# Per-tile handovers between the blocks of a two-layer decoder, and a 128-column middle matmul in the attention's values

## The chip, the cores and the metric

The kernel runs on one core of one Trainium2 chip. The metric is the device time of one execution in microseconds (us); lower is better. TensorE does matmuls and transposes, VectorE (DVE), ScalarE (ACT) and GpSimd (POOL) do the elementwise work, and SyncE (SP) issues most of the DMA transfers. TensorE's clock, as the profiler grants it, has two levels in these traces, 1.2 and 2.4 GHz; the profile gives it as a share of 2.4 GHz.

## The reference

Two layers on a residual stream x of 256 tokens by 1024 columns. Each layer adds a mixer and a feed-forward block, both normalised before and after:

```python
def reference(x, positions, w_in, ...):
    for l in range(DEPTH):                                  # DEPTH = 2
        h = _rmsnorm(x, g_pre_mix[l])
        m = _hybrid_mixer(h, positions, w_in[l], ..., w_o[l])
        x = x + _rmsnorm(m, g_post_mix[l])
        h = _rmsnorm(x, g_pre_ffn[l])
        f = _swiglu(h, ...) if l % 2 == 0 else _moe(h, ...)
        x = x + _rmsnorm(f, g_post_ffn[l])
    return x

def _hybrid_mixer(h, ...):
    proj = h @ w_in                                         # columns cut into three groups of heads
    o_a = sliding-window attention, 4 heads
    o_b = latent attention, 4 heads
    o_c = compressed + selected + windowed attention, 8 heads, gated
    mixed = concatenate([_rmsnorm(o_a), _rmsnorm(o_b), _rmsnorm(o_c)])
    return mixed @ w_o

def _swiglu(h, wg, wu, wd):                                 # dense: 4096 hidden columns
    return (silu(h @ wg) * (h @ wu)) @ wd

def _moe(h, w_router, w_gate, w_up, w_down):                # 8 experts of 3584, two per token
    top_v, top_i = top_k(h @ w_router, 2)
    return sum over e of combine[:, e] * _swiglu(h, w_gate[e], w_up[e], w_down[e])
```

Everything is float32.

## The kernel before

**Tiles and the three products.** The 256 tokens are two tiles of 128 (NT = 2). A float32 product is made of three matmuls in the format fp32r: each operand is split into a rounded part (hi) and a rest (lo), and `passes` (L689 to L691) adds hi·hi, hi·lo and lo·hi in PSUM. Weights come as pieces of 1 MB (128 partitions by 2048 words) that SP loads into a ring `raw` of six slots. For each piece ScalarE makes w_hi (`split`, L1167) and VectorE w_lo = raw - w_hi (`rest`, L1491), in three slots each; TensorE gives a slot back with `piece_used`. Activations are split in the same way: h_hi and h_lo (a block's normalised input), mix_hi and mix_lo (the heads' output), pt_hi and pt_lo (attention weights), act_hi and act_lo (hidden columns), hg_hi and hg_lo (an expert's gathered rows).

**The order of work.** Layer 0's mixer, layer 0's dense feed-forward (a loop over eight chunks of 512 hidden columns), layer 1's mixer, routing, eight experts, the end. Each engine has its own instruction stream in program order; the streams meet in semaphores.

**A handover** leads from one block's last matmul to the next block's first. For each tile in turn: ScalarE squares and sums the block's result (L1159), POOL makes the reciprocal root (`to_rstd`, L631 and the line after), VectorE multiplies it by rstd and g_post (in `post_norm`) and adds it to x. Then `pre_norm`: square, rstd, and VectorE's x·rstd·g_in (L1521), which needs the load of g_in. TensorE transposes the rows (`turn_h`, L704), ScalarE copies them as h_hi (`split_rows`), VectorE makes h_lo (`rest_rows`, L1500). In the kernel before, ScalarE squares both tiles only after the block's last matmul for both, and TensorE begins the next block when both tiles' four halves of h are there (`h_ready` = 4).

**The mixer.** `project` makes the latents (L689 with 256 columns) and the heads' inputs. `attention` runs 24 jobs (heads) as a pipeline: scores (L893, L897), exponentials, transposes of the weights (L910), values (L930 to L932). A values group has three matmuls: pt_hi with v over 128 columns (hi half to the head's own 64 columns, lo half 256 columns further on), pt_hi with v's lo half onto the head's own 64 columns (L931), and pt_lo with v over 128 columns (L932). Near the start of the attention L943 multiplies the compressed branch's weights by its values (four matmuls of 256 columns); L770 makes the latent heads' queries in the projection (four matmuls of 384 columns). Both are plain float32 and leave two records each. `output_projection` multiplies the mixed rows by four pieces of w_o, both tiles for each half piece; VectorE's `rest_mixed` makes mix_lo_ab (L1508) for the first two pieces, after the last group of heads is written out (`group_out(5)`).

**Dense and experts.** `hidden` makes gate and up columns (L993 hi parts, L1000 lo part), the products are transposed (L1019), `down` multiplies them by the down pieces (L1033, L1041). `route` makes the logits with TensorE, VectorE copies them (L1882) and finds the two experts and each token's slot, POOL scatters the rows to `slots_in` in DRAM, and SP loads each expert's rows, which TensorE transposes (`turn_gathered`, L1089). At the end POOL gathers each token's two expert rows from `slots_out` (L675, four gathers, all on one semaphore `y_back`), and VectorE weights, sums and normalises them.

**SP's queue.** SP issues its loads in one order. `gpre_load(1)`, the load of g_pre_ffn into g_in (L511), stands behind `up_pieces(DENSE_AT + 4, 0, dg, 1)`, whose slots come free with the w_lo of earlier pieces, and behind `w1_load(1)`, two loads of layer 1's compression weights.

The functions that the change touches:

## Time and profile before

| what | value |
|---|---|
| three runs | 1713.94, 1714.52, 1736.94 us; median 1714.52 us |
| profiled execution | 1715.0 us, its span 1713.1 us, 20865 instructions |
| TensorE (PE) busy, its weight loads (PEld) | 1586.2 us (93% of the span), 1347.6 us (79%) |
| VectorE, ScalarE, GpSimd busy | 1226.7 us (72%), 1008.7 us (59%), 45.9 us (3%) |
| busy tenths of TensorE in 40 slices | `6998799999979999399999999999999999999993` |
| granted clock in tenths, same slices | `9998899999989957599999999999999999999996` |
| chain that ended last, by engine | PE 87%, DVE 6%, ACT 2%, DMA 2%, issue 1%, POOL 1% |

A slice is 42.8 us. A busy TensorE counts a matmul from its start to its modelled end, so the busy share says nothing of the rate at which it works. The profiled execution lies 0.5 us above the median of the runs.

### The profile page before, as it was taken

What the parts mean: (1) busy time and instruction counts of PE and PEld (TensorE: products, weight loads), DVE (VectorE), ACT (ScalarE), POOL (GpSimd) and SP (SyncE); (2) the same over time, 40 slices, a digit from 0 to 9 for tenths busy, and PEclk for the clock granted to TensorE, in tenths of its full rate; (3) what the DMA queues carried; (4) which work ended last, traced back from release to release, by engine and by line L of the source; (5) the groups of instructions that cost most, each with busy time, mean ns of one, the idle gap of its engine ahead of it and who ended that gap; (6) DMA issues with size and microseconds to landing.
All of it is one profiled execution on the core that took longest, in us unless ns stands there. A gap on an engine that the chain in (4) does not pass through costs nothing.

```text
span 1713.1 us, 20865 instructions
## 1 busy us (share of the span) xinstructions
PE 1586.2 (93%) x7928; PEld 1347.6 (79%) x7928; DVE 1226.7 (72%) x1060; ACT 1008.7 (59%) x978; POOL 45.9 (3%) x77
## 2 busy tenths in 40 slices
PE   6998799999979999399999999999999999999993
PEld 6887678888768897278888888888888888888882
DVE  4756444444447553468888888898888888888983
ACT  4445444344344442267777777777777777777771
POOL 0010100000010000200000000000000000000001
PEclk9998899999989957599999999999999999999996
DMA  9664555555543011379999999999999999999992
GB/s 306 220 222 148 184 172 196 175 193 196 165 123 124 26 50 37 114 282 379 366 374 393 371 381 392 360 392 389 367 393 375 378 387 372 378 393 366 379 349 87
DMA packets 208358, 469.10 MB, mean 274 GB/s; under 512 B 11440, under 2 KB 34672, under 8 KB 208112
## 3 DMA queue, kind: packets, MB, share of 16 engines
q1 hardware_dynamic: 204192, 446.56, 72.5%
q0 software_dynamic: 1536, 16.78, 2.8%
q10 hardware_dynamic: 2576, 5.05, 0.8%
q8 instruction: 33, 0.54, 0.1%
q14 instruction: 21, 0.17, 0.0%
HBM read 461.02 MB, written 19.92 MB: 281 GB/s over the span
## 4 chain that ended last, share of the span: by engine, by line
PE 87%; DVE 6%; ACT 2%; DMA 2%; issue 1%; POOL 1%; POOLq 0%; SPq 0%; ACTq 0%; DVEq 0%
PE ps L993 30%; PE ps L1033 15%; PE ps L1000 15%; PE ps L1041 8%; PE ps L689 3%; PE ps L690 3%; PE ps L691 3%; PE ps L1019 2%; PE ps L932 1%; DVE w_lo L1491 1%; PE ps L897 1%; ACT w_hi L1167 1%; PE ps L930 1%; PE ps L781 1%; PE ps L910 1%
## 5 line engine op out<-in xcount | busy, mean ns | idle before, releaser
L1491 DVE TENSOR_TENSOR w_lo<-raw,w_hi 128x2048 fp32r<-128x2048 f32 x410 | 935.9, 2288 | 271.6 <-ACT w_hi L1167 270.6
L1167 ACT ACTIVATE w_hi<-raw 128x2048 fp32r<-128x2048 f32 x410 | 783.4, 1914 | 360.2 <-PE ps L1000 227.8
L993 PE MATMUL ps<-w_hi,hg_hi 128*128 128x512 f32 x896 | 355.2, 396 | 1.4 <-DVE hg_lo L1934 1.4
L993 PE MATMUL ps<-w_hi,hg_lo 128*128 128x512 f32 x896 | 350.3, 391 | 0.0
L1000 PE MATMUL ps<-w_lo,hg_hi 128*128 128x512 f32 x896 | 240.5, 390 | 0.0
L993 PEld LDWEIGHTS ps<-w_hi,hg_hi 128*128 128x128 f32 x896 | 169.0, 189 | 35.5 <-DVE hg_lo L1934 1.8
L1000 PEld LDWEIGHTS ps<-w_lo,hg_hi 128*128 128x128 f32 x896 | 168.8, 188 | 35.8
L993 PEld LDWEIGHTS ps<-w_hi,hg_lo 128*128 128x128 f32 x896 | 169.0, 189 | 33.8
L1033 PE MATMUL ps<-w_hi,act_hi 128*128 128x512 f32 x576 | 179.2, 392 | 4.2 <-DVE act_lo L1831 4.2
L1033 PE MATMUL ps<-w_hi,act_lo 128*128 128x512 f32 x576 | 178.3, 391 | 0.0
L1041 PE MATMUL ps<-w_lo,act_hi 128*128 128x512 f32 x576 | 151.9, 390 | 0.1
L1033 PEld LDWEIGHTS ps<-w_hi,act_hi 128*128 128x128 f32 x576 | 107.9, 189 | 26.7 <-DVE act_lo L1831 4.7
L1033 PEld LDWEIGHTS ps<-w_hi,act_lo 128*128 128x128 f32 x576 | 108.7, 189 | 22.9
L1041 PEld LDWEIGHTS ps<-w_lo,act_hi 128*128 128x128 f32 x576 | 108.1, 188 | 23.2 <-DVE w_lo L1491 0.8
L993 PE MATMUL ps<-w_hi,h_hi 128*128 128x512 f32 x256 | 100.4, 392 | 1.4 <-DVE h_lo L1500 1.4
L993 PE MATMUL ps<-w_hi,h_lo 128*128 128x512 f32 x256 | 99.7, 389 | 0.0
L1361 ACT ACTIVATE act_hi<-ps 128x512 fp32r<-128x512 f32 (+1 forms) x64 | 41.7, 652 | 91.4 <-PE ps L1019 91.4
L1831 DVE TENSOR_TENSOR act_lo<-ps,act_hi 128x512 fp32r<-128x512 f32 (+1 forms) x64 | 48.1, 752 | 22.1 <-ACT act_hi L1361 21.9
L1000 PE MATMUL ps<-w_lo,h_hi 128*128 128x512 f32 x256 | 63.2, 389 | 0.0
L993 PEld LDWEIGHTS ps<-w_hi,h_hi 128*128 128x128 f32 x256 | 48.1, 188 | 11.5 <-DVE h_lo L1500 1.8
L1000 PEld LDWEIGHTS ps<-w_lo,h_hi 128*128 128x128 f32 x256 | 48.1, 188 | 10.0
L993 PEld LDWEIGHTS ps<-w_hi,h_lo 128*128 128x128 f32 x256 | 48.1, 188 | 9.7
(265 smaller groups left out, 1777.9 us busy)
## 6 DMA issues: line engine op xcount, KB each, us to landing
raw<-in_moe_w_gate_dram SPq DMA_DIRECT2D x112, 1024.0 KB, 7.6
raw<-in_moe_w_up_dram SPq DMA_DIRECT2D x112, 1024.0 KB, 7.0
raw<-in_moe_w_down_dram SPq DMA_DIRECT2D x112, 1024.0 KB, 7.1
raw<-in_w_in_dram SPq DMA_DIRECT2D x16, 1024.0 KB, 7.3
raw<-in_ffn_w_gate_dram SPq DMA_DIRECT2D x16, 1024.0 KB, 5.0
raw<-in_ffn_w_up_dram SPq DMA_DIRECT2D x16, 1024.0 KB, 5.1
raw<-in_ffn_w_down_dram SPq DMA_DIRECT2D x16, 1024.0 KB, 5.0
raw<-in_w_o_dram SPq DMA_DIRECT2D x8, 1024.0 KB, 7.7
```

The lines of the kernel that those rows point to most:

```text
L689: pe.matmul(out, lhs[0], rhs[0], start=start, stop=False, skip_group_check=True)
L690: pe.matmul(out, lhs[0], rhs[1], start=False, stop=False, skip_group_check=True)
L691: return pe.matmul(out, lhs[1], rhs[0], start=False, stop=stop, skip_group_check=True)
L993: pe.matmul(ps[:, bank + t, :], lhs(k, t)[i], hi, start=k == 0 and i == 0, stop=False, skip_group_check=True)
L1000: last = pe.matmul(ps[:, bank + t, :], lhs(k, t)[0], lo, start=False, stop=k == KD - 1, skip_group_check=True)
L1019: last = pe.transpose(ps[:, 2 + t, f * P:(f + 1) * P], sil[:, t, f * P:(f + 1) * P], ident)
L1033: pe.matmul(ps[:, 4 + 2 * t + c2, :], part[:, t, f * P:(f + 1) * P], hi, start=first and f == 0 and i == 0, stop=False, skip_group_check=True)
L1041: last = pe.matmul(ps[:, 4 + 2 * t + c2, :], act_hi[:, t, f * P:(f + 1) * P], lo, start=False, stop=last_one and f == FCH // P - 1, skip_g ...
L1167: act.activation(w_hi[:, n % SPLITS, 0:words], raw[:, n % RING, 0:words], ACT.Copy).then_inc(hi_ready.sem, 1)
L1361: act.activation(act_hi[:, 0:tiles, :], ps[:, 2:2 + tiles, :], ACT.Copy).then_inc(acthi_ready.sem, 1)
L1491: dve.tensor_tensor(w_lo[:, n % SPLITS, 0:words], raw[:, n % RING, 0:words], w_hi[:, n % SPLITS, 0:words].bitcast(F32), ALU.subtract).then ...
L1831: dve.tensor_tensor(act_lo[:, 0:tiles, :], ps[:, 2:2 + tiles, :], act_hi[:, 0:tiles, :].bitcast(F32), ALU.subtract).then_inc(act_ready.sem, 1)
```

## The change

The change turns the handovers into a pipeline over the two tiles, widens one matmul of the values, and reorders some follow-up work.

- `turn_h`, `split_rows`, `rest_rows`, `pre_norm` and `post_norm` work on one tile; `row_bank` gives the PSUM banks of a tile's transposed rows. ScalarE's and VectorE's steps of a handover stand in one order each, `junction(b)`, with the splits of the next block's first pieces between them. POOL's `to_rstd` alternates between the two norms of a tile.
- `post_norm` on VectorE becomes `weighted` (result · g_post, once the square is there) and `updated` (times rstd, plus x). ScalarE's squares write to `junk`.
- `output_projection` does piece 0 for both tiles, then pieces 1 to 3 for tile 0 (signal `near_done`), then for tile 1, with tile 0's transposes before the last of these six steps.
- The dense block begins with `quarter`s: tile 0 of pieces 0 to 2, tile 1's transposes, then tile 1. Its last chunk is unrolled: down pieces by halves, tile 0 ahead of tile 1.
- Layer 1's latents and the logits are made tile by tile. The logits go to PSUM bank 4.
- `keep_clock(count, bank)` issues matmuls of the identity with 384 constant columns whose result nobody reads: one in each of the first two waits for tile 1, three after the dense block, six between the two tiles' logits, nineteen after the routing's last matmuls.
- The middle matmul of a values group takes v over 128 columns, with the two column groups of its output swapped; what it adds outside the head's own 64 columns is not read. The scores stay as they are.
- `rest_mixed(layer, 0)` stands ahead of `group_out(5)`.
- At the end tile 0's sums wait only for tile 0's gathers, and both tiles' products with g_post are made before the last update.

SP's order is unchanged. The diff, cut to its core (what the added functions replace is left out where the functions above show it):

```diff
+
+        def row_bank(b, t, half):
+
+            return (4 + 2 * t if b % 2 else 4 * t) + half
...
                         to_rstd(t, 1, post_sq, post_sq.at(b, t + 1), post_rstd)
+                        if b < 3:
+                            to_rstd(t, 1, pre_sq, pre_sq.at(b + 1, t + 1), pre_rstd)
...
+            def keep_clock(count, bank):
+
+                for i in range(count):
+                    pe.matmul(ps[:, bank, 0:384], ident, con[:, 0:384], start=True, stop=True)
...
+                else:
+
+                    pe.wait_ge(h_ready.sem, h_ready.at(2 * layer, 2))
+                    begin(LATENT_A)
+                    token_major(2, 0, LATENT_A, 0, 256, 0)
+                    keep_clock(1, 7)
+                    turn_h(2 * layer, 1)
+                    begin(LATENT_B)
+                    token_major(2, 256, LATENT_B, 0, 160 + N_GATES, 0)
+                    pe.wait_ge(h_ready.sem, h_ready.at(2 * layer, 4))
+                    for i, col, n in latents:
+                        end(token_major(3, col, i, 0, n, 1))
 
...
-                            pe.matmul(own, lhs[0], v[:, 1, :], start=False, stop=False, skip_group_check=True)
+                            pe.matmul(view(ps, (bank + t) * 512 + col + 256, [[-256, 2], [1, HEAD]]), lhs[0], v,
+                                      start=False, stop=False, skip_group_check=True)
                             last = pe.matmul(wide, lhs[1], v, start=False, stop=(i == t), skip_group_check=True)
...
                 pe.wait_ge(mix_ready.sem, mix_ready.at(layer, 2))
...
+                wait_piece(pe, lo_ready, MIXER_AT[layer] + N_W_IN, 0)
...
+                last.then_inc(piece_used.sem, 1)
+                turn_mixed(layer, 1)
+
+                for i in (1, 2, 3):
...
+                        pe.wait_ge(mix_ready.sem, mix_ready.at(layer, 3))
...
+                        last = product(i, kk, 0)
+                last.then_inc(near_done.sem, 1)
+                pe.wait_ge(mix_ready.sem, mix_ready.at(layer, 4))
+                for i in (1, 2, 3):
+                    for kk in range(HALF_F):
+                        if (i, kk) == (3, 1):
+                            turn_h(2 * layer + 1, 0)
+                        last = product(i, kk, 1)
                     last.then_inc(piece_used.sem, 1)
...
+                def quarter(i, t):
+
+                    n, bank, half = DENSE_AT + i, i // 2 * 2 + t, i % 2
+                    wait_piece(pe, hi_ready, n, 0)
+                    for part in range(2):
+                        if part:
+                            wait_piece(pe, lo_ready, n, 0)
+                        for kk in range(HALF_K):
+                            k = HALF_K * half + kk
+                            lhs, rhs = tokens(k, t), piece_view(n, kk * FCH, [[1, FCH]])
+                            for a in lhs[0:2 - part]:
+                                last = pe.matmul(ps[:, bank, :], a, rhs[part], start=k == 0 and part == 0 and a is lhs[0],
+                                                 stop=k == KD - 1 and part == 1, skip_group_check=True)
+                    return last
+
+                pe.wait_ge(h_ready.sem, h_ready.at(1, 2))
+                for i in (0, 1, 2):
+                    quarter(i, 0)
+                turn_h(1, 1)
+                keep_clock(1, 5)
                 pe.wait_ge(h_ready.sem, h_ready.at(1, 4))
-                gate_up(DENSE_AT, 0, 1, tokens, NT, first=True)
+                for i in (0, 1, 2):
+                    quarter(i, 1).then_inc(piece_used.sem, 1)
+                for t in range(NT):
+                    last = quarter(3, t)
+                last.then_inc(piece_used.sem, 1)
                 turn(1, NT)
...
+
+                def down_half(i, t):
+
+                    n, half = DENSE_AT + 2 + i, i % 2
+                    wait_piece(pe, lo_ready, n, DCH - 1)
...
+                    for ff in range(HALF_F):
+                        f = HALF_F * half + ff
+                        lhs = act_hi[:, t, f * P:(f + 1) * P], act_lo[:, t, f * P:(f + 1) * P]
+                        for c2 in range(2):
+                            last = passes(ps[:, 4 + 2 * t + c2, :], lhs, piece_view(n, ff * D + c2 * 512, [[1, 512]]),
+                                          False, i == 3 and f == FCH // P - 1)
+                    return last
...
+                gate_up(DENSE_AT - 2, DCH - 1, DCH, tokens, NT)
+                pe.wait_ge(act_ready.sem, DCH - 1)
+                down_half(0, 0)
+                down_half(0, 1).then_inc(piece_used.sem, 1)
+                down_half(1, 0)
+                pe.wait_ge(prod_ready.sem, DCH)
+                turn_last(0).then_inc(near_turned.sem, 1)
+                down_half(1, 1).then_inc(piece_used.sem, 1)
+                turn_last(1).then_inc(act_turned.sem, 1)
+                pe.wait_ge(near_act.sem, 1)
+                down_half(2, 0)
+                down_half(3, 0).then_inc(near_done.sem, 1)
+                pe.wait_ge(act_ready.sem, DCH)
+                down_half(2, 1).then_inc(piece_used.sem, 1)
+                down_half(3, 1).then_inc(piece_used.sem, 1)
+                keep_clock(3, 3)
...
+                for t in range(NT):
+                    if t:
+                        keep_clock(6, 0)
+                        turn_h(3, 1)
+                    pe.wait_ge(h_ready.sem, h_ready.at(3, 2 * t + 2))
...
                     route()
+                    keep_clock(19, 0)
                     pe.wait_ge(over_ready.sem, 1)
                     moe_pass(0)
...
+            def post_norm(b, t):
+                if b == 3:
...
+                else:
+                    bank = 2 * t if b % 2 == 0 else 4 + 2 * t
+                    src = ps[:, bank:bank + 2, :].rearrange("p n c -> p (n c)")
+                    if t == 0:
+
+                        act.wait_ge(near_done.sem, b + 1)
...
+                        wait_piece(act, piece_used, (MIXER_AT[b // 2] + N_MIXER, DENSE_AT + 6 * DCH)[b % 2] - 1, 0)
+                square_mean(mean[:, t:t + 1], src, junk[:, t, :], D).then_inc(post_sq.sem, 1)
...
+            def junction(b):
+
+                post_norm(b, 0)
+                pre_norm(b + 1, 0)
+                if b != 1:
+                    split_next(b, 0)
+                    split_rows(b + 1, 0)
+                    post_norm(b, 1)
+                    split_next(b, 1)
+                    pre_norm(b + 1, 1)
+                    split_next(b, 2)
+                    split_rows(b + 1, 1)
+                else:
+                    post_norm(b, 1)
+                    split_rows(b + 1, 0)
+                    pre_norm(b + 1, 1)
+                    split_next(b, 1)
+                    split_rows(b + 1, 1)
...
-                for i in range(3, 6):
-                    split(w_o_at + i, 0)
-                wait_piece(act, piece_used, w_o_at + 3, 0)
...
                 act.wait_ge(mixed_ready.sem, mixed_ready.at(layer, 2))
-                post_norm(2 * layer, lambda t: ps[:, 2 * t:2 * t + 2, :])
+                if layer == DEPTH - 1:
+                    act.activation(router_hi[:, :, :], router[:, :, :], ACT.Copy).then_inc(router_split.sem, 1)
+                junction(2 * layer)
...
+            def weighted(b, t):
+
+                if t == 0:
+                    dve.wait_ge(gpost_landed.sem, gpost_landed.at(b, 16))
+
+                dve.wait_ge(post_sq.sem, post_sq.at(b, t + 1))
+                bank = 2 * t if b % 2 == 0 else 4 + 2 * t
+                link(dve.tensor_tensor(hn[:, t, :].rearrange("p (n c) -> p n c", n=2), ps[:, bank:bank + 2, :],
+                                       g_post[:, :].rearrange("p (n c) -> p n c", n=2), ALU.mult))
+
+            def updated(b, t):
+
+                dve.wait_ge(post_rstd.sem, post_rstd.at(b, t + 1))
+                dve.scalar_tensor_tensor(out=x[:, t, :], in0=hn[:, t, :], scalar=rstd[:, t:t + 1], in1=x[:, t, :],
+                                         op0=ALU.mult, op1=ALU.add).then_inc(x_updated.sem, 1)
...
+            def junction(b):
+                weighted(b, 0)
+                updated(b, 0)
+                if b != 1:
+                    pre_norm(b + 1, 0)
+                    if b == 0:
+                        rest_next(b, 0)
+                    rest_rows(b + 1, 0)
+                    weighted(b, 1)
+                    updated(b, 1)
+                    rest_next(b, 0 if b else 1)
+                    pre_norm(b + 1, 1)
+                    if b == 0:
+                        rest_next(b, 2)
+                    rest_rows(b + 1, 1)
+                    if b == 2:
+                        rest_next(b, 1)
+                        rest_next(b, 2)
+                else:
+                    weighted(b, 1)
+                    pre_norm(b + 1, 0)
+                    updated(b, 1)
+                    rest_rows(b + 1, 0)
+                    pre_norm(b + 1, 1)
+                    rest_next(b, 1)
+                    rest_rows(b + 1, 1)
...
+                rest_mixed(layer, 0)
                 group_out(5)
-                rest_mixed(layer, 0)
...
-                    rest(w_o_at + i, 0)
-                post_norm(2 * layer, lambda t: ps[:, 2 * t:2 * t + 2, :])
+                rest(w_o_at + 3, 0)
+                if layer == DEPTH - 1:
+                    dve.wait_ge(router_split.sem, 1)
+                    dve.tensor_tensor(router_lo[:, :, :], router[:, :, :], router_hi[:, :, :].bitcast(F32), ALU.subtract
+                                      ).then_inc(router_ready.sem, 1)
+                junction(2 * layer)
...
+
+                    product(DENSE_AT + 1, DCH - 1, DCH, NT)
+                    for i in (4, 5):
+                        rest(DENSE_AT + i, DCH - 1)
...
                     rest_w_in(0, 1)
-                    rest_w_in(1, 1)
-                    post_norm(1, lambda t: ps[:, 4 + 2 * t:6 + 2 * t, :])
+                    junction(1)
...
             for t in range(NT):
-
-                dve.wait_ge(y_back.sem, 16 * 2 * NT)
+                dve.wait_ge(y_back[t].sem, 16 * 2)
...
+                dve.wait_ge(f_summed.sem, t + 1)
+                dve.tensor_tensor(hn[:, t, :], f_acc[:, t, :], g_post[:, :], ALU.mult).then_inc(f_weighted.sem, 1)
+            for t in range(NT):
+                dve.wait_ge(f_weighted.sem, t + 1)
+                updated(3, t)
 
```

## Rows read from the trace of the kernel before

**Rows 1.** The page, costliest groups: one VectorE group (busy us, mean ns, idle before, releaser).
```profile
L1491 DVE TENSOR_TENSOR w_lo<-raw,w_hi 128x2048 fp32r<-128x2048 f32 x410 | 935.9, 2288 | 271.6 <-ACT w_hi L1167 270.6
```
**Rows 2.** Waits of TensorE, whole span: line, releaser, total us, times, longest us.
```profile
PE ps L704 <- DVE zone L1521: 38.9, 4, 10.7
...
PE ps L689 <- DVE mix_lo_ab L1508: 6.7, 2, 3.4
...
PE ps L1033 <- DVE act_lo L1831: 4.2, 2, 2.4
```
**Rows 3.** Windows: us, busy by engine, granted TensorE clock, DMA share, GB/s.
```profile
126.00:127.00 1.00, 0.43 (x4) 0.19 (x2) 1.00 (x4) 0.10 (x1) 0.00 (x0) 1.00 0.24 66
...
599.00:600.00 1.00, 0.06 (x1) 0.00 (x0) 1.00 (x4) 0.46 (x3) 0.00 (x0) 1.00 0.00 0
...
620.00:640.00 20.00, 20.00 (x92) 20.00 (x93) 9.51 (x27) 6.85 (x27) 0.00 (x0) 0.50 0.00 1
```
**Rows 4.** The chain of work that ended last, in time order: start, us, what.
```profile
53.26 2.63 PE ps L770 x8
...
103.92 1.99 PE ps L943 x8
...
211.46 3.63 PE ps L993 x16
...
576.56 1.99 PE ps L943 x8
```
**Rows 5.** Timeline, TensorE: the last values matmul of each attention (start, us, what).
```profile
162.37 0.45 PE L932 MATMUL ps<-vc,pt_lo 128*128 128x128 f32 x1
...
655.03 0.45 PE L932 MATMUL ps<-vc,pt_lo 128*128 128x128 f32 x1
```
**Rows 6.** Timeline, layer 0's mixer to dense: TensorE and POOL (in brackets: wait, releaser).
```profile
190.55 0.39 PE L691 MATMUL ps<-w_hi,mix_lo_c 128*128 128x512 f32 x1
...
193.18 0.22 POOL L631 TENSOR_SCALAR var<-mean 128x1 f32<-128x1 f32 x1
...
196.98 1.26 POOL L631 TENSOR_SCALAR var<-mean 128x1 f32<-128x1 f32 x1 [2.92 <-ACT zone L1159]
...
205.72 0.50 PE L993 MATMUL ps<-w_hi,h_hi 128*128 128x512 f32 x1 [1.41 <-DVE h_lo L1500]
```
**Rows 7.** g_pre_ffn's load: SP's queue (timeline), and the DMA issues (KB, us to landing).
```profile
184.55 3.46 SPq L511 DMA_DIRECT2D g_in<-in_g_pre_ffn_dram  x1
...
g_in<-in_g_pre_ffn_dram SPq DMA_DIRECT2D x1, 512.0 KB, 8.5
```
**Rows 8.** Timeline, dense FFN to layer 1's mixer, TensorE.
```profile
476.58 1.98 PE L1041 MATMUL ps<-w_lo,act_hi 128*128 128x512 f32 x8
...
493.37 0.58 PE L689 MATMUL ps<-w_hi,h_hi 128*128 128x256 f32 x1 [1.41 <-DVE h_lo L1500]
```
**Rows 9.** Timeline, layer 1's mixer to the experts: VectorE and TensorE.
```profile
703.87 0.41 DVE L1882 COPY zone<-ps 8x256 f32<-8x256 f32 x1 [0.94 <-PE ps L691]
...
724.63 1.95 PE L1089 MATMUL ps<-con,zone 128*128 128x128 f32 x8 [14.32 <-DMA zone<-slots_in]
...
727.99 0.79 PE L993 MATMUL ps<-w_hi,hg_hi 128*128 128x512 f32 x1 [1.41 <-DVE hg_lo L1934]
...
733.24 0.40 PE L993 MATMUL ps<-w_hi,hg_hi 128*128 128x512 f32 x1
```
**Rows 10.** Groups by line, POOL, the end: busy us, mean ns, idle before.
```profile
L675 POOL DMA_INDIRECT raw<-slots_out,pick_row x4 | 3.8, 950 | 973.0 <-DMA slots_out<-zone 972.1 <-issue 0.9
```
**Rows 11.** Groups by line and shape: values in layer 0's attention, then layer 1's.
```profile
L930 PE MATMUL ps<-vc,pt_hi 128*128 128x128 f32 x48 | 14.3, 298 | 4.0 <-DVE pt_lo L1780 4.0
...
L931 PE MATMUL ps<-vc,pt_hi 128*128 128x64 f32 x48 | 12.1, 252 | 0.0
...
L930 PE MATMUL ps<-vc,pt_hi 128*128 128x128 f32 x48 | 20.6, 429 | 1.0 <-DVE pt_lo L1780 1.0
...
L931 PE MATMUL ps<-vc,pt_hi 128*128 128x64 f32 x48 | 17.4, 362 | 0.0
```

More of the change, by code:

```diff
@@ L411, in decoder_kernel @@
         y_whole = stage("y_whole", 0)
-        y_back = stage("y_back", 0)
+        y_back = [stage(f"y_back{t}", 0) for t in range(NT)]
         dve_chain = stage("dve_chain", 0)
@@ L964, in output_projection, with product @@
             def output_projection(layer):
-                pe.wait_ge(mix_ready.sem, mix_ready.at(layer, 2))
-                for i in range(KD // HALF_F):
-                    n = MIXER_AT[layer] + N_W_IN + i
-                    part = i // 2
-                    if i == 1:
-                        turn_mixed(layer, 1)
+                def product(i, kk, t):
+                    n, part, k = MIXER_AT[layer] + N_W_IN + i, i // 2, HALF_F * i + kk
+                    lhs = [m[part][:, k % 4, t * P:(t + 1) * P] for m in (mix_hi, mix_lo)]
+                    for half in range(2):
+                        last = passes(ps[:, 2 * t + half, :], lhs,
+                                      piece_view(n, kk * D + half * 512, [[1, 512]]), k == 0, k == KD - 1)
+                    return last
@@ L974, in output_projection @@
-                    wait_piece(pe, lo_ready, n, 0)
+                        pe.wait_ge(mix_ready.sem, mix_ready.at(layer, 3))
+                    wait_piece(pe, lo_ready, MIXER_AT[layer] + N_W_IN + i, 0)
                     for kk in range(HALF_F):
-                        k = HALF_F * i + kk
-                        for t in range(NT):
-                            lhs = [m[part][:, k % 4, t * P:(t + 1) * P] for m in (mix_hi, mix_lo)]
-                            for half in range(2):
-                                last = passes(ps[:, 2 * t + half, :], lhs,
-                                              piece_view(n, kk * D + half * 512, [[1, 512]]), k == 0, k == KD - 1)
+                        last = product(i, kk, 0)
@@ L1060, in dense @@
                     turn(i + 1, NT)
-                down(DENSE_AT + 4, DCH - 1, DCH, NT, False, True)
+                def down_half(i, t):
[7 more added lines that the diff above has]
+                                          False, i == 3 and f == FCH // P - 1)
+                    return last
@@ new lines, in turn_last @@
+                def turn_last(t):
+                    for f in range(FCH // P):
+                        last = pe.transpose(ps[:, 2 + t, f * P:(f + 1) * P], sil[:, t, f * P:(f + 1) * P], ident)
+                    return last
+                gate_up(DENSE_AT - 2, DCH - 1, DCH, tokens, NT)
[4 more added lines that the diff above has]
+                pe.wait_ge(prod_ready.sem, DCH)
@@ L1122, in _ @@
             for layer in range(DEPTH):
-                turn_h(2 * layer)
                 project(layer)
@@ L1474, in _ @@
                 moe_pass(N_EXP, True)
-            post_norm(3, lambda t: f_acc[:, t, :])
+            for t in range(NT):
+                post_norm(3, t)
         @block.vector
@@ L1954, in moe_pass @@
                 expert(base + N_EXP - 1, True)
+            for t in range(NT):
+                pre_norm(0, t)
+            for t in range(NT):
+                rest_rows(0, t)
             for layer in range(DEPTH):
-                pre_norm(2 * layer)
                 mixer(layer)
-                b0 = (DENSE_AT, MOE_AT)[layer]
-                pre_norm(2 * layer + 1)
-                rest(b0 + 2, 0)
                 if layer % 2 == 0:
```

172 lines of the change are left out of this document (88 added, 84 removed).

## The prediction

> **What bounds the kernel now.** I read the page first: the span is 1713.1 us and the profiled execution 1715.0 us, so 1.9 us lie around the span; the median of the three runs is 1714.52 us (they reach from 1713.94 to 1736.94), so sums against 1715.0 hold for the median too. The engine table gives TensorE 93% of the span, VectorE 72%, with the w_lo subtraction as its one large group [rows 1]. In the rows of busy tenths TensorE's is full from about 745 us on; a gain has to come from the first 745 us or the last 30. The waits name the places [rows 2]: the transposes of L704 wait for VectorE's normalised rows, 38.9 us in four handovers; the output projection (L689) waits 3.35 us in each layer for mix_lo_ab; the down projection (L1033) waits 2.4 us where the dense loop has ended. Then the granted clock in short windows [rows 3]. In layer 0's attention TensorE is busy for only 0.43 of a window and keeps 1.00 (2.4 GHz). In layer 1 it stands idle for nearly all of 599 to 600 us, and after that the clock is 0.50 (1.2 GHz), with TensorE busy for 20.00 of the 20 us from 620. The price is the difference of two stretches of equal work [rows 4, 5]: layer 0's attention goes from 103.92 to 162.82, 58.9 us, layer 1's from 576.56 to 655.48, 78.9 us. One stretch at the lower clock costs 20 us, and the distance between the shortest and the longest of the three runs, 23 us, is about that.
>
> **The handovers.** Prices: 3.63 us for 16 matmuls of 512 columns, 0.227 us each, so 2.7 us for a quarter (12) and 8.2 us for the 36 that one tile has in pieces 1 to 3 of the output projection [rows 4]; 2.29 us for one w_lo subtraction [rows 1]; 0.66 us for a dummy of `keep_clock`, since L770 has the same 384 columns and takes 2.63 us for four (eight records) [rows 4].
>
> *End of attention, both layers.* `rest_mixed(layer, 0)` goes ahead of `group_out(5)`. Its input is ready while TensorE still does the last head's values, so the two waits of L689 go: -6.7 us [rows 2]. What is late next is the second half of mixed rows, and a whole weight piece (24 matmuls, part of it at 1.2 GHz) lies in front of that.
>
> *Mixer 0 to dense.* From the last matmul of the projection (190.94) to the first dense one (205.72) TensorE does only transposes: 14.8 us [rows 6]. One tile's chain from matmul to transpose takes about 9.4 us (L704's wait), and the other tile now puts five steps of six matmuls, 6.8 us, beside it: 2.6 us left over. But the first tile also needs g_in. Its load stands on SP's queue behind the raw piece that waits for the w_lo of w_o's last piece, and behind two loads of c_w1; it was issued at 184.55 and landed 8.5 us later, at 193.05 [rows 7]. The new order brings that w_lo forward by some 3.4 us only, so g_in lands at about 189.7, while the first tile is ready for it at about 186.5 (projection's end 190.94, less 3.35, less 8.2, plus some 7 for the chain up to there). So the wait at the transposes is nearer to 4.5 us than to 2.6. Then VectorE does the first w_lo ahead of the tile's h_lo (TensorE waits about 1.2 us), and piece 2's w_lo stands behind two operations of tile 1's post-norm, one w_lo and tile 1's normalisation: three operations of about 1.3 us and two of 2.29, 8.5 us, beside quarters of 2.7 us of which it holds up the third by about 2.5 us; tile 1's own rows come another 1.8 us later. Left waiting: 4.5 + 1.2 + 2.5 + 1.8 = 10.0, and with about 1.8 us of transposes, now apart, 11.8 of 14.8: -3 us (0 if the clock falls in the waits, -7 if g_in is early).
>
> *Dense to mixer 1.* The last chunk is unrolled: half a down piece lies beside act_hi and act_lo, so L1033's 2.4 us go [rows 2]. The gap from 478.56 to 493.37 is 14.8 us again, and the latents start at 1.2 GHz, which costs another 2 us [rows 8]. In the new order tile 0 is finished 5.5 us (24 matmuls) ahead of the end, but on VectorE its normalisation stands behind `weighted(1, 1)`, which needs the end itself; I reckon 2.0 us of dummies, 2.1 us of wait, the transposes, 1.8 us for h_lo and 1 to 2 us for the second latent's w_lo. That is 19.2 before against some 10: -9 us (-7 if the latents start slow as well, -10.5 if no wait but those two is left).
>
> *Mixer 1 to the experts.* Same pattern, without the early w_lo on VectorE: the two that follow h_lo of tile 1 (4.6 us) now stand ahead of the copy of the logits (703.87) [rows 9]. The copy comes at about 699.3, and 3.35 of that is counted above: -1.2 us. Behind it come the 19 dummies. At 2.4 GHz they take 12.5 us, at 1.2 GHz 25; between the last rank and the gathered rows TensorE had 14.3 us [rows 9]. If the clock rises after the first 4 or 5, they end about 0.8 us late. In return the transposes (about -1 us) and the first expert's first 12 matmuls run at 2.4 GHz: these took 5.25 us from 727.99 to 733.24 and would take 2.7 [rows 9]. Sum -4 us; from -5 to +6 if all 19 run slowly.
>
> *The end.* The gathers of tile 0 no longer wait for those of tile 1: the four issues take 0.95 us each, with 0.9 us in the gaps between them, so the second ends some 2.5 us before the fourth [rows 10], and tile 0's sums, weighting and square lie ahead. -2.5 us (-2 to -3.5).
>
> *POOL.* Its L631 takes 0.22 us beside VectorE's operation on PSUM, but 1.26 us at 196.98, where VectorE adds x and zone, both in SBUF [rows 6]. In the new order tile 1's L631 meets a w_lo subtraction (raw and w_hi, both in SBUF, 2.29 us) in two of the handovers; I took 1 us for each, which is in the terms above. The Trainium skill (SBUF — State Buffer, Who interferes with whom) says that a VectorE instruction with two SBUF inputs and a GpSimd instruction that reads SBUF exclude each other for a whole instruction; the trace agrees with 0.22 against 1.26 us. By that rule L631 would wait for the end of the subtraction; without it both handovers would be about 1 us shorter, so the sum would move by 2 us.
>
> Sum of the handovers: -6.7 - 3 - 9 - 4 - 2.5 = -25 us, between -33 and -10.
>
> **The values.** The middle matmul of each group of three streams 128 columns in place of 64. Nearest rows [rows 11]: L931 (64 columns) took 252 ns in layer 0 and L930 (128 columns) 298, so 46 ns more; in layer 1 362 against 429, 67 ns more. Three per head and 24 heads make 3.3 us at 2.4 GHz and 4.8 us at mostly 1.2 GHz, if TensorE is the bound. In layer 0 it waits for VectorE or ScalarE in many heads, and there it is free. I take +3 us for both layers at 2.4 GHz; 0 to 6.6.
>
> **The clock in attention.** This decides more than all handovers. The fall in layer 1 came after TensorE had waited twice for pt_lo, 0.6 and then 0.96 us; layer 0 has waits of the same size, at 126 us among others, and the clock stayed [rows 3]. So the two layers do the same and come out differently: it is near the edge. The change leaves the waits and gives TensorE a fifth more streaming in the values of each head. No row gives the price of that; its ends are nothing and the whole 20 us. I take -20 us: half-way states aren't seen, and more work in each head can only speak against a fall.
>
> **The rivals.** (A, my forecast) The handovers give 25, the values cost 3, attention keeps 2.4 GHz in both layers: 1715 - 25 + 3 - 20 = 1673 us. (B) The clock still falls in one of the layers: 1715 - 25 + 4 = 1694 us. For it: the waits of 0.6 and 0.96 us stay, and the profile before shows one such stretch. (C, slower than before) It falls in the early heads of both layers: TensorE is then the bound in all heads, layer 0's attention costs 20 us more, and the wider matmuls are paid in full, 9.6 us: 1715 - 25 + 20 + 9.6 = 1720 us. It decides as soon as layer 0's stretch too is at 0.50 and the handovers give less than 29.6. Against it: more streaming per head. (D) The pipeline over the tiles is none, since both tiles' chains go through the same ScalarE, POOL and VectorE in one order, and TensorE's waits only come later: then the end of attention and the last gathers remain, 1715 - 6.7 - 2.5 + 3 = 1709 us with the clock as before.
>
> **How the numbers follow.** Chances: A 0.55, B 0.30, C 0.08, D 0.07. The predicted time is A's, 1673 us. A's own range is 1662 to 1688 (handovers from -33 to -10). With B's upper end, 1702, it holds the time 8 times in 10: 1662 to 1702. Two per cent, about what a measurement of this kernel can tell from no change, is 34 us, 1680. Four fifths of A lie below that: faster 0.45, same 0.53, slower 0.02.
>
> **What would show it.** In the profile after: granted clock 1.00 from the first head's scores to the last values in both layers, and two stretches of 59 to 61 us (A), or one of about 80 (B). No wait of L689 for mix_lo_ab. L704's waits down from 38.9 us in four to under 20 in more and shorter ones, that of the first handover ended by the g_in load. First dense matmul of both tiles' gate done about 6 us earlier than before (with the 3.35), the latents 9 us after that, logits 4.6 us. Expert 0's first matmuls at 0.23 us apart. I'm wrong above all if the clock falls in attention; next, if the dummies ahead of the experts run at 1.2 GHz.

## The result and the profile after

The changed kernel takes 1664.8 us (median of ten executions, 1663.86 to 1669.78), the kernel before 1714.35 us in the same series (1713.24 to 1737.64). The ratio is 0.9676 with a 95% interval of 0.9633 to 0.9718: 3.2% faster, clear of the 2% that separate a change from none. The forecast was 1673 us in a range of 1662 to 1702, but with a higher chance for "within 2%" (0.53) than for "faster" (0.45). The profiled execution took 1665.46 us, its span is 1663.6. Executions of kernels with the 64-column matmul stand in groups 17 to 22 us apart, which I take, from their mean clocks (about 0.96, 0.95 and 0.93 for the kernel before) and from the profiled ones, to be a fall of the clock in none, one or both attentions; for these kernels a profile says more than a median.

Both spans cut at the same marks, in us:

| stretch | before | after | difference |
|---|---|---|---|
| start to the compressed values, layer 0 | 103.92 | 103.37 | -0.55 |
| attention, layer 0 | 58.90 | 57.53 | -1.37 |
| from there to the output projection | 3.35 | 0.62 | -2.73 |
| projection, handover, dense block | 312.39 | 307.44 | -4.95 |
| handover, layer 1 up to its attention | 98.00 | 89.37 | -8.63 |
| attention, layer 1 | 78.93 | 57.51 | -21.42 |
| from there to the output projection | 3.35 | 0.62 | -2.73 |
| projection, routing, up to expert 0 | 69.15 | 64.20 | -4.95 |
| experts | 957.92 | 958.70 | +0.78 |
| end | 27.19 | 24.24 | -2.95 |

The attentions give 22.8 us of the 49.5, the rest 26.7. The two attentions in the windows view of the changed kernel (columns as in [rows 3]):

```profile
103.37:160.90 57.53, 52.35 (x414) 49.12 (x414) 42.59 (x116) 36.87 (x131) 7.37 (x14) 1.00 0.77 256
...
558.33:615.82 57.49, 52.31 (x414) 49.10 (x414) 42.57 (x116) 36.88 (x131) 1.44 (x2) 1.00 0.12 38
```

Same work, same 57.5 us, granted clock 1.00 in both. Before, layer 1's stretch had a mean of 0.65, and layer 0's was not clean either, which the windows of the kernel before show:

```profile
103.92:162.82 58.90, 53.70 (x414) 50.42 (x414) 41.87 (x114) 36.93 (x131) 7.35 (x14) 0.97 0.75 250
156.00:159.00 3.00, 2.14 (x19) 1.90 (x19) 2.68 (x8) 1.04 (x3) 0.00 (x0) 1.00 0.00 0
160.00:163.00 3.00, 2.82 (x14) 2.63 (x12) 0.14 (x1) 1.19 (x2) 0.00 (x0) 0.50 0.00 0
576.56:655.48 78.92, 76.71 (x414) 74.97 (x414) 43.04 (x114) 37.03 (x131) 1.44 (x2) 0.65 0.08 27
```

Its last three microseconds ran at 0.50: that is the 1.4 us by which 58.9 exceeds 57.5.

The waits of TensorE after (columns as in [rows 2]):

```profile
PE ps L716 <- DVE zone L1660: 20.1, 5, 10.7
PE ps L961 <- DVE pt_lo L1952: 10.4, 20, 1.0
...
PE ps L1179 <- DVE zone L2057: 2.3, 1, 2.3
...
PE ps L1078 <- DVE act_lo L2006: 1.8, 1, 1.8
PE ps L1038 <- DVE hg_lo L2109: 1.6, 1, 1.6
...
PE ps L702 <- DVE mix_lo_ab L1647: 1.2, 2, 0.6
```

The transposes (L704 before, L716 now) wait 20.1 us instead of 38.9; 10.7 of either is the kernel's very start. The projection's wait for mix_lo_ab is 0.6 us in each layer instead of 3.35, the down projection's 2.4 us are gone. The waits for pt_lo inside attention have not gone: 20 of them, up to 1.0 us.

The first handover in the timeline (SP, VectorE, TensorE, POOL):

```profile
178.35 3.47 SPq L521 DMA_DIRECT2D g_in<-in_g_pre_ffn_dram  x1
...
186.90 1.28 DVE L1660 SCALAR_TENSOR_TENSOR zone<-x,rstd,g_in 128x1024 f32<-128x1024 f32 x1 [6.34 <-DMA g_in<-in_g_pre_ffn_dram]
...
188.24 1.97 PE L716 MATMUL ps<-con,zone 128*128 128x128 f32 x8 [4.74 <-DVE zone L1660]
...
197.77 1.01 POOL L641 TENSOR_SCALAR var<-mean 128x1 f32<-128x1 f32 x1 [2.89 <-ACT zone L1265]
198.75 1.20 PE L1106 MATMUL ps<-w_lo,h_hi 128*128 128x512 f32 x4 [0.86 <-DVE w_lo L1631]
...
203.01 1.20 PE L1106 MATMUL ps<-w_lo,h_hi 128*128 128x512 f32 x4 [1.25 <-DVE w_lo L1631]
...
206.67 0.50 PE L1106 MATMUL ps<-w_hi,h_hi 128*128 128x512 f32 x1 [0.92 <-DVE h_lo L1639]
```

VectorE stands for 6.34 us at the g_in load and TensorE for 4.74 behind it, while tile 1's last projection step, which could fill the hole, is queued behind those transposes. The clock was at 0.50 from 186 to 193 us.

### The profile page after: what moved, and what is told of

Its sections match the earlier page's. It is cut to its first block, busy times and chain, and to the rows that moved or that the text cites. A ratio compares the mean times of both kernels' runs of the same rounds, so it can differ in the third digit from the quotient of the medians.

```text
span 1663.6 us, 21036 instructions
## 1 busy us (share of the span) xinstructions
PE 1573.6 (95%) x8012; PEld 1325.5 (80%) x8012; DVE 1224.2 (74%) x1061; ACT 1007.5 (61%) x979; POOL 41.4 (2%) x77
## 4 chain that ended last, share of the span: by engine, by line
PE 85%; DVE 7%; ACT 3%; issue 2%; DMA 1%; POOL 1%; ACTq 0%; SPq 0%; POOLq 0%; DVEq 0%
PE ps L1038 31%; PE ps L1045 15%; PE ps L1078 15%; PE ps L1086 7%; PE ps L702 3%; PE ps L703 3%; PE ps L704 3%; PE ps L1064 2%; DVE w_lo L1631 2%; ACT w_hi L1273 1%; PE ps L723 1%; PE ps L813 1%; DVE pt_lo L1952 1%; PE ps L716 1%; PE ps L929 1%
## 5 line engine op out<-in xcount | busy, mean ns | idle before, releaser
L1078 PE MATMUL ps<-w_hi,act_hi 128*128 128x512 f32 x544 | 168.8, 392 | 1.8 <-DVE act_lo L2006 1.8
L1078 PE MATMUL ps<-w_hi,act_lo 128*128 128x512 f32 x544 | 168.0, 390 | 0.0
L1086 PE MATMUL ps<-w_lo,act_hi 128*128 128x512 f32 x544 | 144.9, 392 | 0.0
L1078 PEld LDWEIGHTS ps<-w_hi,act_lo 128*128 128x128 f32 x544 | 102.4, 188 | 21.5
L1038 PE MATMUL ps<-w_hi,h_hi 128*128 128x512 f32 x224 | 87.8, 392 | 0.0
L1038 PE MATMUL ps<-w_hi,h_lo 128*128 128x512 f32 x224 | 87.2, 389 | 0.0
L1045 PE MATMUL ps<-w_lo,h_hi 128*128 128x512 f32 x224 | 55.3, 389 | 0.0
L2000 DVE TENSOR_TENSOR zone<-zone,ps 128x512 f32<-128x512 f32 (+1 forms) x64 | 47.9, 748 | 8.9 <-PE ps L1045 8.9
L702 PE MATMUL ps<-h_hi,w_hi 128*128 128x256 f32 x176 | 50.4, 286 | 0.0
L704 PE MATMUL ps<-h_hi,w_lo 128*128 128x256 f32 x176 | 49.8, 283 | 0.0
```

What stands on the lines that cost most here:

```text
L702: pe.matmul(out, lhs[0], rhs[0], start=start, stop=False, skip_group_check=True)
L704: return pe.matmul(out, lhs[1], rhs[0], start=False, stop=stop, skip_group_check=True)
L1038: pe.matmul(ps[:, bank + t, :], lhs(k, t)[i], hi, start=k == 0 and i == 0, stop=False, skip_group_check=True)
L1045: last = pe.matmul(ps[:, bank + t, :], lhs(k, t)[0], lo, start=False, stop=k == KD - 1, skip_group_check=True)
L1078: pe.matmul(ps[:, 4 + 2 * t + c2, :], part[:, t, f * P:(f + 1) * P], hi, start=first and f == 0 and i == 0, stop=False, skip_group_check=True)
L1086: last = pe.matmul(ps[:, 4 + 2 * t + c2, :], act_hi[:, t, f * P:(f + 1) * P], lo, start=False, stop=last_one and f == FCH // P - 1, skip_g ...
```

## The experiments

A run has six executions, or twelve where said. They ran in three series, each on one chip and beside the kernel before: runs 1, 2, 4 and the first kernel of 5; runs 3, 7 and the first kernel of 6; and the repeat in 5, the second kernel of 6 and run 8. The changed kernel itself ran in the second and third series:

> The changed kernel once more, unaltered, so that the other kernels of this call have it beside them on the same chip: 1663.9 to 1669.8 us as before, clock 1.00 in both attentions.

> The changed kernel unaltered, beside the three below on the same chip: 1663.5 to 1669 us.

They took 1664.47 us (1663.48 to 1668.83) and 1663.55 us (1662.93 to 1665.59).

**1. The changed kernel with 64 columns in the middle matmul.**

```diff
-pe.matmul(view(ps, (bank + t) * 512 + col + 256, [[-256, 2], [1, HEAD]]), lhs[0], v, ...)
+pe.matmul(ps[:, bank + t, col:col + HEAD], lhs[0], v[:, 1, :], ...)
```

> The changed kernel with the values' middle matmul back at 64 columns, all else kept. Theory W (the wider matmul is what holds the clock in attention): the granted clock falls to 0.50 inside layer 1's attention again, so that layer's stretch from the first compressed values to the last values matmul goes from 57.5 us back to some 79 us and the time from 1664.8 to about 1686 us in most executions. Theory H (the new handovers hold it, because the idle stretch ahead of the projection is gone or because the attention now starts at another moment): the clock stays at 1.00 in both attentions and the time stays within 2 us of 1664.8. On the price of the width: the sum before took 1.5 us per layer at full clock; if the three matmuls of a group already go out 0.334 us apart with 64 columns, it is nothing, and a stretch at full clock keeps its 57.5 us.

1708.54 us (1690.61 to 1712.1, twelve executions: four up to 1695.3, eight from 1707.18). Windows of both attentions:

```profile
104.24:182.98 78.74, 76.57 (x415) 75.01 (x416) 44.42 (x116) 37.04 (x131) 7.36 (x14) 0.65 0.55 187
581.92:660.50 78.58, 76.41 (x415) 74.85 (x416) 44.43 (x116) 37.05 (x131) 1.44 (x2) 0.65 0.09 28
```

All the new handovers are in it, and the clock falls in both layers. Theory H is out; theory W predicted one fall and got two.

**2. The kernel before with 128 columns, nothing else.** The same edit the other way round.

> The kernel before with only the middle matmul of the values widened to 128 columns. Theory W: no fall of the clock in either attention, nor in the last three microseconds of layer 0's, 1714.35 - 21.4 - 1.4 = about 1691.5 us, and no execution near 1737. Theory H: layer 1's attention falls as before, 1714 us with some executions at 1736, plus 0 to 5 us for the width.

1689.2 us (1686.71 to 1692.86; ratio to the kernel before 0.9864, 0.9801 to 0.9927). Windows of both attentions:

```profile
103.98:161.51 57.53, 52.37 (x414) 49.15 (x414) 41.86 (x114) 36.81 (x131) 7.36 (x14) 1.00 0.76 256
577.50:636.63 59.13, 53.99 (x414) 50.76 (x414) 41.85 (x114) 36.93 (x131) 1.44 (x2) 0.97 0.11 37
```

The width alone brings 25.2 us against the 1714.35 of the series of the result, all of its price included (in this series the kernel before had a median of 1735.44). By the ratio that is 1.4%, clear of no change but short of the 2%. Layer 1's last three microseconds still ran at 0.50 in this profile, hence 59.13. What lies between 1689.2 and the changed kernel's 1664.5, measured in another series, is the handovers: 24.7 us.

**3. The amount or the form.** As in 1, with one more matmul of 64 columns into columns nobody reads; the values are the same.

```diff
+pe.matmul(ps[:, bank + t, col + 256:col + 256 + HEAD], lhs[0], v[:, 0, :], start=False, stop=False, ...)
```

> The changed kernel with the middle matmul at 64 columns and a further matmul of 64 columns beside it, which adds pt_hi times v's hi half to columns that nobody reads: as many columns as the wide form, in one more instruction per group. If what TensorE streams in each head holds the clock (theory W), it stays at 1.00 in both attentions and each takes 57.5 us or up to 3 us more (72 further matmuls of about 0.11 us, some in idle time), 1665 to 1671 us. If the form of the wide matmul matters (two column groups in one instruction) and not the amount, it falls as with 64 columns alone, 1690 to 1712 us.

1673.3 us (1671.41 to 1675.87), the attentions in windows:

```profile
103.16:163.68 60.52, 58.98 (x486) 56.99 (x486) 43.36 (x116) 37.03 (x131) 7.36 (x14) 1.00 0.73 244
563.52:626.15 62.63, 61.09 (x487) 59.24 (x488) 43.67 (x116) 37.14 (x131) 1.44 (x2) 0.96 0.10 35
```

The clock holds but for the last microseconds of layer 1 (0.96). So the form with two column groups in one instruction is not needed. That the number of columns alone decides is not shown by this run, because the added instructions also shorten the waits for pt_lo, to 8 of at most 0.5 us from 20 of up to 1.0:

```profile
PE ps L962 <- DVE pt_lo L1954: 2.9, 8, 0.5
```

The wide form left those waits as they were and held the clock all the same (run 2: 20 waits, 10.3 us). As a separate instruction the same columns cost 3.0 us in layer 0 (60.52 against 57.53), inside the wide matmul nothing.

**4. `rest_mixed` ahead of `group_out(5)` alone, in the kernel before.**

```diff
+rest_mixed(layer, 0)
 group_out(5)
-rest_mixed(layer, 0)
```

> The kernel before with only rest_mixed(layer, 0) ahead of group_out(5). By the profile of the changed kernel the wait ahead of the output projection goes from 3.35 to about 0.62 us in each layer, so -5.5 us, about 1709 us with the clock in attention as before. A rival: the second half of the mixed rows then comes later and TensorE waits for it inside the projection; then the sum of both waits stays as it was and so does the time. Theory H in its narrow form (the moment at which layer 1's attention starts decides) would let the clock in layer 1 come out differently although nothing in the attention's heads was touched; theory W leaves it at 0.50 there.

1706.88 us over twelve executions (1686.86 to 1723.92); the kernel before reached from 1693.21 to 1740.17 in that series. The times alone do not show the step (ratio 0.9948, interval 0.9893 to 1.0004). In the profile (1703.6 us, clock fallen in layer 1 as before) the waits for mix_lo_ab are gone, 3.35 us per layer. The attentions take 59.23 and 78.94 us, so the narrow theory H is not borne out. This profile is 11.4 us shorter than the one before, more than the 6.7 us of the two waits; another 3.1 us lie between layer 1's output projection and expert 0, at a mean clock of 0.73 instead of 0.70.

**5. g_in early in the changed kernel.**

```diff
+gpre_load(1)
 up_pieces(DENSE_AT + 4, 0, dg, 1)
 w1_load(1)
-gpre_load(1)
```

> The changed kernel with the load of g_pre_ffn issued ahead of the two gate pieces and the two compression weights on SP's queue. If VectorE's 6.3 us wait for g_in and TensorE's 4.74 us wait at tile 0's transposes come from that load alone, the wait falls to about 0.6 us as in layer 1, the clock does not fall between 186 and 193 us, which costs some 1.5 to 2 us, and the time drops by 5 to 6.5 us to about 1659 us. Rival: the gate pieces, now loaded later, are missed at once by TensorE, and the gain is below 2 us.

1660.6 us (1658.17 to 1661.9). Repeated beside the changed kernel:

> The changed kernel with g_pre_ffn's load ahead of the gate pieces on SP's queue, as in the first call, now beside the changed kernel itself: 4 us below it, of the 6 that the first handover gives; the rest goes back where the clock falls in layer 1's projection, if that is not chance.

1661.08 us (1658.75 to 1663.38) against 1663.55. The load is now issued at 166.34 us, and the wait at the transposes shows what it did:

```profile
166.34 0.35 SPq L521 DMA_DIRECT2D g_in<-in_g_pre_ffn_dram  x1
...
183.11 1.16 PE L716 MATMUL ps<-con,zone 128*128 128x128 f32 x8 [0.66 <-DVE zone L1660]
```

4.74 us became 0.66, and the projection with the transposes in it takes 25.2 us instead of 31.25. Only 2.5 to 4 of these 6 us arrive. The windows from layer 1's first latent to its attention, first this kernel, then the changed one:

```profile
468.35:556.12 87.77, 83.59 (x639) 79.38 (x639) 51.58 (x95) 35.61 (x59) 3.72 (x8) 0.91 0.38 118
```
```profile
475.47:558.33 82.86, 78.61 (x638) 74.58 (x638) 51.59 (x95) 35.60 (x59) 3.73 (x8) 0.98 0.41 126
```

Work that nobody touched takes 4.9 us longer at a clock of 0.91 instead of 0.98. But 82.86 is the shortest of the changed kernel's three profiles; the other two have 85.04 us and, in the series of the repeat, 85.09:

```profile
474.19:559.28 85.09, 81.48 (x638) 77.24 (x638) 51.58 (x95) 35.82 (x59) 3.72 (x8) 0.94 0.39 123
```

The repeat's own profile has 87.73 us at 0.91, so 2.6 us is the fairer difference. Which stretch of layer 1's projection falls to 0.50 differs from run to run; why, is open.

**6. The two w_lo of the handover to the experts behind the routing.** On VectorE, `rest_next(2, 1)` and `rest_next(2, 2)` go from the end of `junction(2)` to the end of `route()`.

> The changed kernel with the two w_lo subtractions of the handover to the experts moved on VectorE from ahead of the copy of the logits to the end of the routing. If they hold the copy back (it ran 2.3 us after the logits were done), TensorE's wait at the transposes of the logits goes from 2.3 to about 0.5 us and the experts begin 1.8 us earlier: about 1663 us. Rival: TensorE gets to the first expert no earlier, since the nineteen identity matmuls or the gathered rows end at the same moment, or the late w_lo are missed; then no difference.

1664.91 us (1664.11 to 1666.67) against 1664.47: nothing. The wait at L1179 did go from 2.3 to 0.6 us. It came back at POOL, whose four scatters of the tokens' rows are issued just when VectorE now subtracts:

```profile
665.75 4.48 DVE L1631 TENSOR_TENSOR w_lo<-raw,w_hi 128x2048 fp32r<-128x2048 f32 x2
666.48 2.56 POOL L678 DMA_INDIRECT slots_in<-zone,pick_row  x1 [16.09 <-DVE pick_row L2080]
669.34 1.76 POOL L678 DMA_INDIRECT slots_in<-zone,pick_row  x1 [0.30 <-issue]
671.40 0.95 POOL L678 DMA_INDIRECT slots_in<-zone,pick_row  x1 [0.30 <-issue]
...
679.82 1.13 PE L1196 MATMUL ps<-con,zone 128*128 128x128 f32 x8 [0.66 <-DMA zone<-slots_in]
```

The changed kernel has 1.13 and 0.98 us for the first two. So a wait was added ahead of the two subtractions:

```diff
+dve.wait_ge(rows_placed.sem, 16 * 2 * NT)
 rest_next(2, 1)
 rest_next(2, 2)
```

> The changed kernel with the two w_lo subtractions behind the routing as before, but started only when the four scatters have landed. In the kernel in which they started with the scatters, the first two scatters took 2.56 and 1.76 us in place of 1.13 and 0.98. If the subtractions held the scatters up, these are back at 1.13 and 0.98 us, the experts begin 1.8 us earlier against the logits and the time is 1.5 to 2 us below the changed kernel's. Rival: the scatters' time has another cause, or the late w_lo are missed at the first expert; then no difference or slower.

The scatters are back, as the timeline shows:

```profile
666.62 1.13 POOL L678 DMA_INDIRECT slots_in<-zone,pick_row  x1 [16.13 <-DVE pick_row L2080]
668.05 0.98 POOL L678 DMA_INDIRECT slots_in<-zone,pick_row  x1 [0.30 <-issue]
```

From the last logits matmul to the first expert it is 24.4 us instead of 25.3, half of the 1.8; the wait for the rows at L1196 is gone and TensorE comes straight from the nineteen identity matmuls, which are now what ends last. The whole kernel shows none of it: 1664.54 us (1660.99 to 1666.86) against 1663.55. As to the time the rival was right.

**7. No identity matmuls.** All calls of `keep_clock` removed.

> The changed kernel without any of the 30 identity matmuls of keep_clock. If they hold the clock, layer 1's latents run at 0.50 for some 3.4 to 7 us, the logits' second tile and the first expert's matmuls too, and the time is 3 to 6 us longer, 1668 to 1671 us. Rival: the profile of the changed kernel shows 0.50 from 650 to 667 us and again from 681 to 684 us in spite of 25 of them, so all but the three behind the dense block do nothing, and the time is within 1.5 us of 1664.8.

1670.73 us (1668.13 to 1672.72) against 1664.47: 6 us by the medians, 4.3 between the two profiles. No one place carries it: 1.0 of the 4.3 lies in layer 0's projection and handover (32.1 against 31.15), 1.05 from the first latent to layer 1's attention (86.09 against 85.04), 1.25 from layer 1's projection to expert 0. Another 1.0 lies ahead of layer 0's attention, which has no such matmuls, and is not theirs: the changed kernel's own profiles differ by as much there (103.37 and 102.40). The stretch that the nineteen used to cover:

```profile
652.00:690.00 38.00, 13.61 (x62) 11.51 (x63) 14.03 (x39) 3.01 (x6) 4.38 (x5) 0.51 0.40 155
```

**8. All together**, with five identity matmuls in place of three behind the dense block and two behind the first expert's transposes.

> All that the runs point to, together: g_pre_ffn's load early, the two w_lo behind the scatters, five in place of three identity matmuls behind the dense block, and two more behind the first expert's transposes, where the changed kernel's clock was at 0.50 from 681 to 684 us. Expected 1664.5 - 4 - 1.8 - 1 to 2 = about 1657 us; 1654 us if layer 1's projection keeps 1.00 throughout.

1656.78 us (1655.21 to 1659.34; ratio to the kernel before 0.9615, 0.9552 to 0.9678), 6.8 us under the changed kernel of the same series. The expert's wait for hg_lo, 1.6 us, is 0.3 idle now, the attentions take 57.5 us each, and the first latents to attention still 85.07 us at 0.94.

## Why the prediction was right and wrong

**Wrong: the chances, and with them the verdict "within 2%".** The step that failed is the clock in attention with the chance of 0.30 for rival B, "For it: the waits of 0.6 and 0.96 us stay". The waits stayed, 10 in each attention, up to 1.0 us, and the clock stayed at 1.00 all the same. No execution of a kernel with 128 columns took as long as one of the same kernel with 64 columns and a fallen attention (at most 1692.86 us with the old handovers and 1672.72 with the new, against 1713 and 1690.61); their profiles have 57.5 us in every attention but one, of 59.13. The prediction had the mechanism in hand ("more streaming per head") and treated it as a leaning. Runs 1 and 2 show that the width decides: with 64 columns the clock falls even with all new handovers, with 128 it holds even without them, but for the last three microseconds of one attention. Rival C, a fall in both layers, lost with B. That the central case came true is in part luck, since no row told whether a fifth more streaming was enough. Its reason, "half-way states aren't seen", was wrong: layer 0's tail before was one, and 59.13 and 62.63 us are others. The range was loose, too: A's 1662 takes the values at nothing as well as the handovers at -33, its 1688 does not take the values at 6.6, and B's upper end, 1702, is not worked out.

**Wrong: +3 us for the values.** It was taken from the durations of single matmuls, 252 against 298 ns [rows 11]. What counts is the distance from start to start. The first values of layer 0's attention, before and after, in the timeline:

```profile
108.05 0.33 PE L930 MATMUL ps<-va,pt_hi 128*128 128x128 f32 x1 [0.21 <-DVE pt_lo L1780]
108.21 0.24 PE L931 MATMUL ps<-va,pt_hi 128*128 128x64 f32 x1
108.29 0.31 PE L932 MATMUL ps<-va,pt_lo 128*128 128x128 f32 x1
108.43 0.27 PE L930 MATMUL ps<-va,pt_hi 128*128 128x128 f32 x1
108.55 0.24 PE L931 MATMUL ps<-va,pt_hi 128*128 128x64 f32 x1
108.62 0.30 PE L932 MATMUL ps<-va,pt_lo 128*128 128x128 f32 x1
```
```profile
107.50 0.33 PE L961 MATMUL ps<-va,pt_hi 128*128 128x128 f32 x1 [0.21 <-DVE pt_lo L1952]
107.66 0.27 PE L962 MATMUL ps<-va,pt_hi 128*128 128x128 f32 x1
107.77 0.28 PE L964 MATMUL ps<-va,pt_lo 128*128 128x128 f32 x1
107.88 0.27 PE L961 MATMUL ps<-va,pt_hi 128*128 128x128 f32 x1
108.00 0.27 PE L962 MATMUL ps<-va,pt_hi 128*128 128x128 f32 x1
108.11 0.28 PE L964 MATMUL ps<-va,pt_lo 128*128 128x128 f32 x1
```

A group of three takes 0.33 to 0.34 us from L932 to L932 (L964 to L964) in both: 0.11 us per matmul, whether one of them streams 64 columns or 128. The lower bound, 0, was right. At 1.2 GHz a group takes 0.64 us, again with 64 columns (162.37 - 161.73 before) and with 128 (635.80 - 635.16 in run 2), so C's 9.6 us for the values had no ground either. The Trainium skill (TensorE: Matmul & The Clock Gate, section LDWEIGHTS (loading the stationary operand)) puts a weight load at the number of its columns divided by 1.2 in ns, an estimate of 107 ns for 128. The 0.11 us at 2.4 GHz agree with it, the 0.21 us per matmul at 1.2 GHz do not; if the load sets the distance, the term would have been nothing.

**Too small: the clock's price.** -20 us compared layer 1 with layer 0 and overlooked that layer 0's tail had itself run at 0.50. The attentions gave 22.8 us in the profiles. Values and tail together make 5.8 of the 8 us by which 1673 was too high: -22.8 in place of -20 + 3.

**Right in the sum: the handovers,** -25 us forecast, -26.7 in the profiles and -24.7 between run 2 and the changed kernel. Two signs were missed narrowly: an attention takes 57.5 us instead of 59 to 61, and L704's waits came to 20.1 us instead of under 20. Term by term:
- End of attention: -5.5 for -6.7; what is late next, 0.6 us a layer, was named and priced at nothing.
- Mixer 0 to dense: with L1033's 2.4 us -5.4 was forecast for that stretch, -4.95 came. The trap of g_in was there, 4.74 us for 4.5, and run 5 shows that its load is the cause. That the size fits so well is partly luck: the tile was ready for g_in at 182.72 (the end of POOL's rstd) instead of 186.5, and the load landed at about 186.9 instead of 189.7. The waits for w_lo and h_lo behind it were 3.0 us in place of 5.5, but the clock fell in the gap.
- Dense to mixer 1: -8.63 for -6.6 (without L1033), a little past the bound. In this profile the latents ran at 1.00 from the start, 0.12 us apart instead of the 0.21 of the kernel before. In the changed kernel's two later profiles they begin at 0.50, and the stretch gives about -6.4.
- Mixer 1 to the experts: -4.95 for -4. The 0.78 us by which the experts grew did not recur: in the two later profiles they took 956.4 and 956.6 us. The two w_lo stand ahead of the logits' copy, as reckoned, and TensorE waits 2.3 us for it. The clock rose after three of the nineteen identity matmuls, at about 667.4 us, not after 4 or 5, and TensorE went on to the transposes at once (677.93 to 677.96). That the first expert's matmuls keep 2.4 GHz was not so in this profile (0.43 us apart) and was so in the second one (0.23).
- The end: -2.95 for -2.5. Rival D, no pipeline, is out.
- POOL: L641 beside the subtraction took 1.01 us, as assumed, against 0.22 to 0.23 beside no such operation.

## What to carry to other kernels

Price a wider matmul by the distance between starts, not by its duration: here that distance was 0.11 us with 64 and with 128 columns, so the columns were free. And where a stage alternates between TensorE's two clock levels, a little more matmul work per step can be worth about as much as all the work on the handovers around it (25.2 against 24.7 us here); try it alone first. When a w_lo, a copy or a load is moved in an engine's order, look at who shares VectorE's and GpSimd's time at the new place.

## What the runs showed of the hardware

Columns that nobody reads kept TensorE at 2.4 GHz through an attention with ten waits of up to 1.0 us, at no cost: 57.5 us against 78.7 (run 1) for the same result.

An indirect scatter of GpSimd takes longer beside a VectorE subtraction whose two inputs lie in SBUF: 2.56 and 1.76 us instead of 1.13 and 0.98, the first ending 1.0 us after the first subtraction (665.75 + 2.29 = 668.04, 669.04). With the subtraction moved behind the scatters, the 1.13 and 0.98 us are back. The Trainium skill (SBUF — State Buffer, Who interferes with whom) infers that a `tensor_tensor` takes only the shared read interface while making descriptors needs the write interface. These runs do not contradict that: the scatter also takes its row numbers, pick_row, as an input, and which of its steps was held up is not shown. What they do show is that an indirect scatter can be delayed by a `tensor_tensor`.

A gain ahead of a stage can be taken back inside it: of 6 us won at g_in's load, 2.6 to 4.9 went where layer 1's projection, untouched, ran at a mean clock of 0.91 instead of 0.94 to 0.98.
